# One factor of VectorE's S5 tables in PSUM, and five tables on VectorE instead of four

## The chip, the cores and the metric

The kernel runs on one core of a Trainium2 chip. The metric is the time of one execution on the device in microseconds, the median of several runs. The work is spread over TensorE (matrix products), VectorE, ScalarE, GpSimd and SyncE; the last issues most of the DMA transfers. ScalarE and GpSimd issue transfers on queues of their own.

## The reference, cut to what matters

The program is two blocks in float32 on 256 latent and 256 context tokens of width 1024: a layer of multi-head latent attention, a layer norm, a layer with an S5 state space model, and then a second block with pooling, gating, cross attention and a feed-forward part. The change lies in the output projection of the attention layer:

```
y_lat, y_ctx = _mla_mixer(h_lat, h_ctx, ...)       # ends with  ... @ mla_w_out
x   = _layernorm(DEEPNORM_ALPHA * x   + gt * y_lat,   ln_g[0], ln_b[0])
ctx = _layernorm(DEEPNORM_ALPHA * ctx + gt_c * y_ctx, ln_g[0], ln_b[0])
y_lat, _ = _s5_mixer(x_modulated, ctx_modulated, ...)
```

The S5 layer has 128 groups with 64 complex states and 16 channels each, in two directions. It is computed in chunks of eight tokens. For that it needs, for each group and direction, the products of the powers of the discretised state matrix with the input matrix (the B tables) and with the output matrix (the C tables). They depend on parameters alone, so they can be formed at any time before the S5 layer.

## The kernel before

**The tables.** The 128 groups are dealt out to 16 blocks (`NB5`) of four pairs. A block's tables are formed in two halves, one for each direction. A half is two complex products of 128 x 512 numbers, one for B and one for C, and each complex product is four multiplications, one subtraction and one addition. The result of each product goes to HBM (`spill_bm`, `spill_cp`), from where the S5 layer reads it back. For B, both factors are rows that lie in HBM and are repeated over the partitions by the load: `spill_cols` (repeated over eight powers) and `spill_pows` (repeated over sixteen channels). For C, one factor is the powers `pw` on the chip, repeated over channels by the access pattern, and the other is a small tile of C, repeated over powers. All operands lie in SBUF.

**Who forms them.** GpSimd forms 12 of the 16 tables (`N_POOL`), ten of them (`POOL_AHEAD`) during the attention layer and the output projection. It then waits until the layer norm has put out all its rows (`h_lat`, `h_ctx`), and forms the last two beside the S5 input projection. VectorE forms four (`N_DVE`) in the output projection. ScalarE issues VectorE's DMAs: `table_rows(h)` loads the two sets of rows of half h (two transfers of 512 KB, in one of four buffers), and a store of 512 KB follows each product, from two buffers (one for each direction).

**The output projection.** TensorE computes it as four units of 256 output columns; each unit takes two groups of eight weight blocks from a ring of four slots of 1 MB that SyncE fills. The units use two pairs of banks (0 to 3) in turn. Once a unit is done, VectorE adds it to the residual stream (`residual`, four operations with one operand in a bank), and only then may the unit after next use its banks (`unit_free`). The first steps of the layer norm's sums (`x_sum`) follow each residual. After the last residual TensorE computes the means (`first_layer_norm`), and after the norm the S5 input projection starts.

**The order on VectorE** is written out by hand: table 0, residual 0, table 1, residual 1, table 2, residual 2, table 3, residual 3. On ScalarE the stores stand in the order of the products, and after both stores of half h the rows of half h + 3 are asked for:

```
act.wait_ge(dve_table_set, 4 * (2 * n + d) + 4)
act.dma_start(spill_cp[N_POOL + n, :, w], ...).then_inc(dve_stored[d], 16)
if 2 * n + d + 3 < 2 * N_DVE:
    table_rows(2 * n + d + 3)
```

Before it writes an output buffer, VectorE waits for both stores of the half before last (`dve_stored[d]`, count 32 * n).

Of the kernel before, what the change touches and what calls it, by code (L numbers as in the profile page):

```python
# [7 lines left out]
ALU = mybir.AluOpType  # L8
ACT = mybir.ActivationFunctionType
# [4 lines left out]
P = 128  # L14
# [16 lines left out]
G5, CH5, ST5 = 128, 16, 64  # L31
L5 = 8
# [3 lines left out]
GP5 = G5 // 2  # L36
BLK = 4
NB5 = GP5 // BLK
# [1 line left out]
KW5 = (2 * L5 - 1) * CH5  # L40
NTAB = 4 * BLK * L5 * CH5
NBC = 4 * BLK * CH5
N_POOL = 12
POOL_AHEAD = 10
N_DVE = NB5 - N_POOL
N_TURN = 12
LAT_DVE = 5
# [108 lines left out]
def program(nc, a, out, spill_b, spill_cols, spill_pows, spill_bm, spill_cp, spill_trig, spill_k):  # L156
    ctx = ExitStack()
    with ctx:
# [3 lines left out]
        def sem(name):  # L162
            return ctx.enter_context(nc.semaphore(name))
# [10 lines left out]
        cond = sb("cond", KD, 32)  # L174
# [4 lines left out]
        pw = sb("pw", 2, NPW, P)  # L179
# [6 lines left out]
        psum = [ctx.enter_context(nc.psum_tensor(f"bank{i}", [P, 512], F32)) for i in range(8)]  # L186
# [25 lines left out]
        eps = cst[:, C_EPS:C_EPS + 1]  # L212

        at_col = {}
        for t, names in enumerate(VEC_TILES):
            n = t * P
# [55 lines left out]
        at_prob = c1.at  # L272
        cos_cat, sin_cat = c1(P), c1(P)
        c_spare = c1(N_DVE * NBC)
        c1.at += 10 * P - N_DVE * NBC
        half = NTAB // 2
        dve_rows = [[c1(2, half // 2) for _ in range(2)]]
# [33 lines left out]
        dve_bm = [after_heads(2, half // 2) for _ in range(2)]  # L311
        dve_cp = [after_heads(2, half // 2) for _ in range(2)]
        dve_tmp = [after_heads(half // 2) for _ in range(4)]
        dve_c = c_spare.rearrange("p (n z d q c) -> p n z d q c", n=N_DVE, z=2, d=2, q=BLK)
# [92 lines left out]
        xr = c3(KD, S)  # L407
# [40 lines left out]
        par_got = sem("s5_parameter_steps")  # L448
# [44 lines left out]
        gen_b_in = [sem(f"gen_b{i}_in") for i in range(2)]  # L493
        bm_stored = sem("bm_stored")
        cp_stored = sem("cp_stored")
        dve_rows_in = [sem(f"dve_rows{i}_in") for i in range(4)]
        dve_c_in = sem("dve_c_in")
        dve_table_set = sem("dve_table_set")
        dve_stored = [sem(f"dve_tables{i}_stored") for i in range(2)]
        trig_stored = [sem(f"trig{i}_stored") for i in range(3)]  # L500
        bm_in = [sem(f"bm_in{i}") for i in range(2)]
# [74 lines left out]
        n = 0  # L576
# [8 lines left out]
        n = 0  # L585
# [2 lines left out]
            n += k  # L588
        unit_at["end"] = n
        assert n % 2 == 0  # L590

        def kf_bank(b):

# [1078 lines left out]
        def _(act):  # L1672
            link = Link(act, a_link)
# [149 lines left out]
            def table_rows(h):  # L1823

                n, d = h // 2, h % 2
                w = slice(d * half, (d + 1) * half)
                to = h % 4
                act.dma_start(dve_rows[to][0].rearrange("p z r -> p (z r)"),
                              spill_cols[N_POOL + n, :, w].unsqueeze(0).to_broadcast([L5, CH5, half])).then_inc(dve_rows_in[to], 16)
                act.dma_start(dve_rows[to][1].rearrange("p z r -> p (z r)"),  # L1830
                              spill_pows[N_POOL + n, :, w].unsqueeze(1).to_broadcast([L5, CH5, half])).then_inc(dve_rows_in[to], 16)

            act.wait_ge(normed, 8)
            act.wait_ge(cols_stored, 48)
            table_rows(0)
            act.dma_start(dve_c.rearrange("p n z d q c -> p n (z d q c)"), a["s5_c"][:, N_POOL:NB5, :]).then_inc(dve_c_in, 16)
            act.wait_ge(proj_done, 1)
            product_out(0)
            project(0, 1)
# [27 lines left out]
            act.wait_ge(av_set, HEADS)  # L1867
            table_rows(1)
            table_rows(2)
            for n in range(N_DVE):  # L1870
                for d in range(2):
                    w = slice(d * half, (d + 1) * half)
                    act.wait_ge(dve_table_set, 4 * (2 * n + d) + 2)
                    act.dma_start(spill_bm[N_POOL + n, :, w], dve_bm[d].rearrange("p z r -> p (z r)")).then_inc(dve_stored[d], 16)
                    act.wait_ge(dve_table_set, 4 * (2 * n + d) + 4)
                    act.dma_start(spill_cp[N_POOL + n, :, w], dve_cp[d].rearrange("p z r -> p (z r)")).then_inc(dve_stored[d], 16)
                    if 2 * n + d + 3 < 2 * N_DVE:
                        table_rows(2 * n + d + 3)
                    if n == 2 and d == 0:
                        act.activation(cond[:, 0, 0:1], eps, ACT.Sqrt)  # L1880

            def keys_out(s):

# [214 lines left out]
            for s in range(2, 6):  # L2098
                act.wait_ge(slot_done, at + s + 1)
                for m in range(2):  # L2100
                    t = 2 * (s - 2) + m
# [124 lines left out]
        def _(dve):  # L2226
            link = Link(dve, v_link)
            tt, ts, stt = dve.tensor_tensor, dve.tensor_scalar, dve.scalar_tensor_tensor
# [28 lines left out]
            x, n, r, p, m, e = dt_t  # L2257
# [128 lines left out]
            for z in range(2):  # L2386
                for n in range(4):
                    src = bcol[:, z, n * 32:(n + 1) * 32, :].rearrange("p (b q) c -> p q b c", q=BLK)
                    o = cols_b[:, z, n].rearrange("p q (b c) -> p q b c", c=CH5)
# [27 lines left out]
            for r in range(2):  # L2417
                rows = slice(r * ROPE, (r + 1) * ROPE)
# [106 lines left out]
                        stt(out=xk, in0=bank[:, j * lo:j * lo + S], scalar=g, in1=xk, op0=ALU.mult, op1=ALU.add)\  # L2525
                            .then_inc(x_new, 1)

            def complex_product(o, xr, xi, yr, yi, free):

                v = [t if len(xr.shape) == 2 else t.rearrange("p (q i c) -> p q i c", q=BLK, c=CH5) for t in dve_tmp]  # L2530
                link.upto(0)
                link.post(tt(v[0], xr, yr, ALU.mult))
                link.post(tt(v[1], xi, yi, ALU.mult))
                link.post(tt(v[2], xi, yr, ALU.mult))
                link.post(tt(v[3], xr, yi, ALU.mult))
                if free:
                    dve.wait_ge(*free)
                link.upto(2)
                tt(o[0], v[0], v[1], ALU.subtract).then_inc(dve_table_set, 1)
                link.upto(0)  # L2540
                tt(o[1], v[2], v[3], ALU.add).then_inc(dve_table_set, 1)

            def table(n, d):

                b = N_POOL + n
                dve.wait_ge(dve_rows_in[n % 2 * 2 + d], 32 * (n // 2 + 1))
                if n or d:
                    dve.wait_ge(dve_table_set, 4 * (2 * n + d))
                rows, powers = dve_rows[n % 2 * 2 + d]
                complex_product([dve_bm[d][:, z] for z in range(2)], rows[:, 0], rows[:, 1], powers[:, 0], powers[:, 1],  # L2550
                                (dve_stored[d], 32 * n) if n else None)
                dve.wait_ge(dve_c_in, 16)
                dve.wait_ge(dve_table_set, 4 * (2 * n + d) + 2)
                dims = [P, BLK, L5, CH5]
                fwd = slice(0, L5) if d == 0 else slice(1, L5 + 1)
                pr, pi = (pw[:, z, fwd, d * GP5 + b * BLK:d * GP5 + (b + 1) * BLK].rearrange("p i q -> p q i").unsqueeze(3)
                          .to_broadcast(dims) for z in range(2))
                cr, ci = (dve_c[:, n, z, d, :, :].unsqueeze(2).to_broadcast(dims) for z in range(2))
                complex_product([dve_cp[d][:, z].rearrange("p (q i c) -> p q i c", q=BLK, c=CH5) for z in range(2)], cr, ci, pr, pi,
                                None)  # L2560

            dve.wait_ge(alpha_set, 2)
            for n in range(4):
                if n < N_DVE:
                    for d in range(2):
                        table(n, d)
                i, s = Step(n // 2, NSLOT), n % 2
                residual(i, s, 0, True, at, u0, i, i + (at + 2 * s + 2))
                dve.wait_ge(x_new, i * 2 + 4 * (s + 1))
                dve.sem_inc(unit_free[(u0 + s) % 2], 2)  # L2570
                if n < 3:
                    for lo, x in ((0, xc), (S, xl)):
                        v = x_sum[:, lo:lo + S]
                        if n == 0:
                            link.post(tt(v, x[:, 0, :], x[:, 1, :], ALU.add))
                        else:
                            link.upto(1)
                            link.post(tt(v, v, x[:, 2 * n, :], ALU.add))
                    if n:
                        for lo, x in ((0, xc), (S, xl)):  # L2580
                            v = x_sum[:, lo:lo + S]
                            link.upto(1)
                            link.post(tt(v, v, x[:, 2 * n + 1, :], ALU.add))
                    if n == 2:
                        link.upto(0)
                        dve.sem_inc(row_sum, 1)
# [212 lines left out]
            for at, (lo, hi) in enumerate(((0, 7), (7, 8))):  # L2799
                dve.wait_ge(yt_set, NB5 + at)  # L2800
                w = slice(lo, hi)
# [387 lines left out]
        def _(pool):  # L3189
            tt = pool.tensor_tensor  # L3190
# [74 lines left out]
            def tables(b):  # L3265
                for d in range(2):
                    b_table(b, d)
                    c_table(b, d)
                if b + 2 < N_POOL:
                    load_c(b + 2)  # L3270
# [8 lines left out]
            pool.tensor_scalar(xc[:, :, :], xc[:, :, :], ALPHA, None, ALU.mult).then_inc(alpha_set, 1)  # L3279
            pool.wait_ge(h_lat, KD)  # L3280
            pool.tensor_scalar(xl[:, :, :], xl[:, :, :], ALPHA, None, ALU.mult).then_inc(alpha_set, 1)
            for b in range(1, POOL_AHEAD):
                tables(b)
            pool.wait_ge(h_lat, H_DVE)
            pool.wait_ge(h_ctx, H_ACT)
            for b in range(POOL_AHEAD, N_POOL):
                tables(b)

            pool.wait_ge(slot_done, ring_at["mla_out"] + 8)
            pool.wait_ge(bm_stored, 32 * N_POOL)  # L3290
            pool.wait_ge(cp_stored, 32 * N_POOL)
# [134 lines left out]
```

## Time and profile before

| | us |
|---|---|
| median of 3 runs | 1555.17 (1548.11 to 1557.96) |
| the profiled execution, as timed | 1551.32 |
| its span in the profile | 1549.5 |
| TensorE busy | 1471.1 (95%) |
| VectorE busy | 915.7 (59%) |
| GpSimd busy | 488.3 (32%) |
| ScalarE busy | 379.5 (24%) |

The profile is one execution. Its span runs from the first to the last instruction of the program, and the time as timed is 1.8 us longer. TensorE is busy nearly throughout, so the time of another engine matters where TensorE waits for it. Start times below are microseconds from the start of the span. In a name such as `arena<-bank,arena` the left side is what is written and the right side what is read; a bank lies in PSUM, all other tiles in SBUF.

### The profile page before, as it was taken

How to read it: one execution, taken by the hardware profiler on the slowest of the kernel's cores; microseconds unless marked ns; L12 is line 12 of the kernel's file. 1: busy time of each engine (PE TensorE's matmuls, PEld its weight loads, DVE VectorE, ACT ScalarE, POOL GpSimd, SP SyncE). 2: the span in 40 equal slices, each digit the busy share in tenths (PEclk: the TensorE clock that was granted, in tenths of full speed). 3: DMA queues.
4: the chain of work that ended last, by engine and by line, in shares of the span. 5: the costliest groups of instructions: out<-in, count | busy, mean ns of one | idle time of the engine just before them, and what ended most of it. 6: DMA issues, size and time to landing. Idle time of an engine off the chain costs nothing.

```text
span 1549.5 us, 26042 instructions
## 1 busy us (share of the span) xinstructions
PE 1471.1 (95%) x10184; PEld 1093.8 (71%) x10184; DVE 915.7 (59%) x1693; ACT 379.5 (24%) x910; POOL 488.3 (32%) x462
## 2 busy tenths in 40 slices
PE   6999899999899779999888999999999999999998
PEld 3444465665544368876666888888888888888887
DVE  6947165665699989768769664542362143432374
ACT  1123333433200031235544210000121011233311
POOL 0149999999898059611110000000000000000000
PEclk9999999999999899999999999999999999999999
DMA  9688887888899626689997825252433332343530
GB/s 391 205 259 235 210 213 206 211 215 196 212 277 287 252 39 191 239 284 319 314 307 242 318 109 217 112 214 82 161 138 136 136 136 98 147 160 139 242 150 28
DMA packets 70037, 310.89 MB, mean 201 GB/s; under 512 B 15408, under 2 KB 19632, under 8 KB 45488
## 3 DMA queue, kind: packets, MB, share of 16 engines
q1 hardware_dynamic: 35456, 219.17, 39.1%
q0 software_dynamic: 26160, 65.59, 18.1%
q10 hardware_dynamic: 8320, 24.73, 4.7%
q8 instruction: 71, 1.16, 0.3%
q14 instruction: 30, 0.25, 0.0%
HBM read 263.41 MB, written 46.01 MB: 200 GB/s over the span
## 4 chain that ended last, share of the span: by engine, by line
PE 50%; DVE 2%; issue 1%; DMA 1%; ACT 1%; SPq 0%; ACTq 0%; DVEq 0%
PE bank L988 23%; PE bank L1395 11%; PE bank L1623 4%; PE bank L1280 3%; PE bank L1533 2%; PE bank L1324 2%; PE bank L1347 1%; PE bank L1300 1%; DMA arena<-in_glu 1%; PE bank L1359 1%; PE bank L1336 0%; PE bank L1583 0%; PE bank L1570 0%; PE bank L1549 0%; DVE gate L3101 0%
## 5 line engine op out<-in xcount | busy, mean ns | idle before, releaser
L988 PE MATMUL bank<-arena,ring 128*128 128x256 f32 x960 | 208.7, 379 | 0.0
L988 PEld LDWEIGHTS bank<-arena,ring 128*128 128x128 f32 x960 | 182.4, 190 | 24.8
L988 PE MATMUL bank<-gate,ring 128*128 128x256 f32 (+1 forms) x640 | 193.3, 464 | 1.1 <-DVE gate L2467 1.1
L988 PE MATMUL bank<-ht,ring 128*128 128x256 f32 (+1 forms) x544 | 175.1, 481 | 0.1
L988 PEld LDWEIGHTS bank<-gate,ring 128*128 128x128 f32 x640 | 121.4, 190 | 72.6 <-issue 62.7
L988 PEld LDWEIGHTS bank<-ht,ring 128*128 128x128 f32 x544 | 102.5, 190 | 69.8 <-issue 60.6
L1395 PE MATMUL bank<-arena 128*128 128x256 f32 x576 | 127.2, 379 | 1.7 <-DVE pw L2820 1.7
L1395 PEld LDWEIGHTS bank<-arena 128*128 128x128 f32 x576 | 108.8, 190 | 16.6 <-issue 2.1
L3078 DVE SCALAR_TENSOR_TENSOR arena<-arena,col 128x256 f32<-128x256 f32 x44 | 21.3, 484 | 86.0 <-ACTq L2156 84.3
L1280 PE MATMUL bank<-xc,ring 128*128 128x256 f32 x256 | 67.8, 400 | 2.1 <-issue 2.1
L2440 DVE TENSOR_REDUCE arena<-bank 128x1 f32<-128x256 f32 (+1 forms) x64 | 35.4, 553 | 47.9 <-PE bank L1085 25.0
L1280 PEld LDWEIGHTS bank<-xc,ring 128*128 128x128 f32 x256 | 45.5, 191 | 13.3 <-issue 8.1
L3232 POOL TENSOR_TENSOR arena<-arena 128x512 f32<-128x512 f32 x24 | 31.8, 1325 | 69.9 <-issue 58.9
L1806 ACT ACTIVATE bank<-bank,arena 128x256 f32<-128x256 f32 (+1 forms) x64 | 35.5, 555 | 63.6 <-DVE arena L2441 63.2
L1082 PE MATMUL bank<-arena 128*128 128x256 f32 (+1 forms) x128 | 48.6, 503 | 2.4 <-DVE ht L2448 2.4
L2742 DVE TENSOR_TENSOR ht<-bank,gate 128x256 f32<-128x256 f32 x64 | 26.4, 412 | 39.3 <-PE bank L1324 38.5
L1395 PE MATMUL bank<-ring,arena 128*128 128x256 f32 x192 | 44.7, 387 | 0.8 <-DVE pw L2820 0.8
L1395 PEld LDWEIGHTS bank<-ring,arena 128*128 128x128 f32 x192 | 37.1, 194 | 6.7 <-issue 1.6
L2448 DVE TENSOR_SCALAR ht<-bank,arena 128x256 f32<-128x256 f32 (+1 forms) x64 | 39.5, 617 | 2.3
L1324 PE MATMUL bank<-gate,arena 128*64 128x64 f32 x1024 | 35.5, 229 | 5.1 <-issue 5.1
L1082 PEld LDWEIGHTS bank<-arena 128*128 128x128 f32 x128 | 24.0, 194 | 22.4 <-issue 21.0
L2820 DVE TENSOR_TENSOR arena<-bank,arena 128x256 f32<-128x256 f32 x32 | 12.8, 422 | 42.6 <-PE bank L1395 42.6
(484 smaller groups left out, 2757.6 us busy)
## 6 DMA issues: line engine op xcount, KB each, us to landing
ring<-in_w_up SPq DMA_DIRECT2D x22, 1024.0 KB, 4.7
ring<-in_mod_tail SPq DMA_DIRECT2D x16, 1024.0 KB, 7.1
arena<-s_b_powers SPq DMA_DIRECT2D x16, 1024.0 KB, 9.7
ring<-in_glu SPq DMA_DIRECT2D x16, 1024.0 KB, 7.5
arena<-in_glu SPq DMA_DIRECT2D x16, 1024.0 KB, 9.1
arena<-s_b_rows POOLq DMA_DIRECT2D x24, 512.0 KB, 11.2
arena<-s_power_rows POOLq DMA_DIRECT2D x24, 512.0 KB, 11.7
s_b_powers<-arena POOLq DMA_DIRECT2D x24, 512.0 KB, 4.9
```

The source lines that it names most:

```text
L988: mm = pe.matmul(psum[2 * (u % 2) + m][:, 0:mv.free_size()], ring[:, sl, k, m * P:(m + 1) * P], mv, start=(kg == 0 and k == 0), stop=(kg = ...
L1082: pe.matmul(psum[2 + t][:, 0:w], qh[e][:, t * P:(t + 1) * P], ckv[:, 0:w], start=True, stop=False)
L1280: mm = pe.matmul(psum[2][:, 0:S], ring[:, s % 2, k, t % 2 * P:(t % 2 + 1) * P], h_s5[:, k, :], start=(k == 0), stop=(k == KD - 1), skip_gr ...
L1324: mm = pe.matmul(psum[4 + z][g * ST5:(g + 1) * ST5, (d * BLK + q) * NC5:(d * BLK + q + 1) * NC5], bm[b % 2][:, d, z, q, g * ST5:(g + 1) * ...
L1395: mm = pe.matmul(psum[bank][:, 0:MT2], lhs[:, k, :], rhs[:, k, :], start=(first and k == 0), stop=(last and k == 7), skip_group_check=True)
L1533: mm = pe.matmul(psum[2 * ((u0 + s) % 2) + m][:, 0:MT2], mem_t[:, k, m * P:(m + 1) * P], ring[:, sl, k, :], start=(k == 0), stop=(k == KD ...
L1623: mm = pe.matmul(psum[bank][:, 0:MT2], lhs[:, k, :], rhs(k), start=(first and k == 0), stop=(last and k == KH - 1), skip_group_check=True)
L1806: act.activation(psum[2 + t][:, 0:w], psum[2 + t][:, 0:w], ACT.Exp, bias=sm[:, e, 1, t:t + 1], scale=SM_SCALE, accum_out=sm[:, e, 2, t:t + ...
L2440: link(dve.tensor_reduce(sm[:, e, 0, t:t + 1], psum[2 + t][:, 0:w], AX.X, ALU.max))
L2448: ts(prob[e][:, t, 0:w], psum[2 + t][:, 0:w], sm[:, e, 3, t:t + 1], None, ALU.mult).then_inc(prob_set, 1)
L2742: link.post(tt(p[:, :, :, w], x[:, :, :, w], c, ALU.mult))
L3232: step(tt(v1, br, pr, ALU.mult))
```

## The change

ScalarE copies one factor of each of VectorE's products into two PSUM banks (real and imaginary part) ahead of the product: for B the rows from `spill_cols`, for C the repeated powers. The B products use banks 4 and 5, the C products banks 6 and 7. Each of VectorE's six operations of a complex product then has one operand in a bank and one in SBUF; two of the four multiplications write their result over the factor in the bank. VectorE forms five tables instead of four, GpSimd eleven instead of twelve, and GpSimd forms all of them without the wait for the layer norm. The order on VectorE becomes: tables 0 and 1, residual 0, tables 2 and 3, residual 1, table 4, residual 2, residual 3. ScalarE asks for the rows of half h + 3 after both stores of half h and after the copies for half h + 1.

```diff
-N_POOL = 12
-POOL_AHEAD = 10
+N_POOL = 11
...
+        def factor_bank(q):
+
+            return psum[4 + 2 * (q % 2)], psum[5 + 2 * (q % 2)]
...
+            def rows_to_psum(h):
+
+                act.wait_ge(*rows_in(h))
+                for z in range(2):
+                    act.copy(factor_bank(2 * h)[z][:, :], dve_rows[h % 4][0][:, z]).then_inc(factor_set, 1)
+
+            def powers_to_psum(h):
+
+                n, d = h // 2, h % 2
+                for z in range(2):
+                    act.copy(factor_bank(2 * h + 1)[z][:, :].rearrange("p (q i c) -> p q i c", q=BLK, c=CH5),
+                             c_powers(N_POOL + n, d, z)).then_inc(factor_set, 1)
+
+            act.wait_ge(par_got, 7)
+            rows_to_psum(0)
+            powers_to_psum(0)
+            for h in range(2 * N_DVE):
+                n, d = h // 2, h % 2
+                w = slice(d * half, (d + 1) * half)
+                act.wait_ge(dve_table_set, 4 * h + 2)
+                act.dma_start(spill_bm[N_POOL + n, :, w], dve_bm[d].rearrange("p z r -> p (z r)")).then_inc(dve_stored[d], 16)
+                if h + 1 < 2 * N_DVE:
+                    rows_to_psum(h + 1)
+                act.wait_ge(dve_table_set, 4 * h + 4)
+                act.dma_start(spill_cp[N_POOL + n, :, w], dve_cp[d].rearrange("p z r -> p (z r)")).then_inc(dve_stored[d], 16)
+                if h + 1 < 2 * N_DVE:
+                    powers_to_psum(h + 1)
+                if h + 3 < 2 * N_DVE:
+                    table_rows(h + 3)
+            act.activation(cond[:, 0, 0:1], eps, ACT.Sqrt)
...
+            def complex_product(q, o, yr, yi, free):
+
+                shaped = [t if len(yr.shape) == 2 else t.rearrange("p (q i c) -> p q i c", q=BLK, c=CH5)
+                          for t in (*(x[:, :] for x in factor_bank(q)), *dve_tmp[2 * (q % 2):2 * (q % 2) + 2])]
+                xr, xi, v0, v1 = shaped
+                dve.wait_ge(factor_set, 2 * q + 2)
+                if q > 1:
+                    dve.wait_ge(dve_table_set, 2 * q - 2)
+                link.post(tt(v0, xr, yr, ALU.mult))
+                link.post(tt(v1, xi, yr, ALU.mult))
+                link.upto(1)
+                link.post(tt(xr, xr, yi, ALU.mult))
+                link.upto(1)
+                link.post(tt(xi, xi, yi, ALU.mult))
+                if free:
+                    dve.wait_ge(*free)
+                link.upto(1)
+                tt(o[1], v1, xr, ALU.add).then_inc(dve_table_set, 1)
+                link.upto(0)
+                tt(o[0], v0, xi, ALU.subtract).then_inc(dve_table_set, 1)
...
+            tables_ahead = [(0, 1), (2, 3), (4,), ()]
             dve.wait_ge(alpha_set, 2)
             for n in range(4):
-                if n < N_DVE:
+                for t in tables_ahead[n]:
                     for d in range(2):
-                        table(n, d)
+                        table(t, d)
                 i, s = Step(n // 2, NSLOT), n % 2
                 residual(i, s, 0, True, at, u0, i, i + (at + 2 * s + 2))
...
-            for b in range(1, POOL_AHEAD):
+            for b in range(1, N_POOL):
                 tables(b)
             pool.wait_ge(h_lat, H_DVE)
             pool.wait_ge(h_ctx, H_ACT)
-            for b in range(POOL_AHEAD, N_POOL):
-                tables(b)
-
```

The load of the C tile is counted on the semaphore of the first rows, and ScalarE's activation that loads the square root's table moves from the middle of the loop to its end.

## Rows read from the trace of the kernel before

**Rows 1.** Busy time by stage: length, each engine's us (instructions), PEclk, DMA share, GB/s.
```profile
418.00:500.00 82.00, 82.00 (x192) 36.32 (x192) 80.82 (x66) 0.00 (x0) 74.91 (x63) 1.00 0.92 275
500.00:528.00 28.00, 28.00 (x66) 12.35 (x66) 26.33 (x47) 1.49 (x2) 0.50 (x1) 1.00 0.83 301
528.00:554.00 26.00, 13.58 (x44) 10.03 (x43) 22.96 (x35) 8.24 (x14) 0.00 (x0) 0.80 0.25 94
...
641.00:659.00 18.00, 18.00 (x102) 15.52 (x104) 9.87 (x19) 5.05 (x11) 7.25 (x6) 1.00 0.86 345
```

**Rows 2.** Timeline of TensorE: start, us, line, xcount, [idle before <- what ended it].
```profile
417.74 110.13 PE L988 MATMUL bank<-gate,ring 128*128 128x512 f32 x256 [1.15 <-DVE gate L2467]
...
534.70 1.22 PE L1169 MATMUL bank<-xc,avg_d 128*128 128x256 f32 x2 [5.97 <-DVE xl L2525]
...
581.11 1.97 PE L1212 MATMUL bank<-cst,arena 128*128 128x128 f32 x8 [4.98 <-DVE arena L2667]
```

**Rows 3.** VectorE's groups, 418 to 500, GpSimd working: xcount | busy us, mean ns.
```profile
L2541 DVE TENSOR_TENSOR arena<-arena 128x512 f32<-128x512 f32 x8 | 13.2, 1646 | 0.0
...
L2525 DVE SCALAR_TENSOR_TENSOR xc<-bank,mod,xc 128x256 f32<-128x256 f32 x4 | 1.9, 471 | 0.0
```

**Rows 4.** VectorE's groups, 500 to 535, GpSimd idle.
```profile
L2541 DVE TENSOR_TENSOR arena<-arena 128x512 f32<-128x512 f32 x8 | 5.5, 684 | 0.0
...
L2525 DVE SCALAR_TENSOR_TENSOR xc<-bank,mod,xc 128x256 f32<-128x256 f32 x4 | 1.9, 474 | 0.0
```

**Rows 5.** VectorE's groups, 559 to 641, GpSimd working again.
```profile
L2667 DVE TENSOR_TENSOR arena<-bank,arena 128x512 f32<-128x512 f32 x10 | 6.6, 683 | 0.1
...
L2667 DVE TENSOR_TENSOR arena<-arena,gate 128x512 f32<-128x512 f32 x3 | 4.6, 1549 | 0.3
```

**Rows 6.** Timeline of VectorE: first operations of halves 4, 5 and 7.
```profile
499.41 0.69 DVE L2532 TENSOR_TENSOR arena<-arena 128x512 f32<-128x512 f32 x1
...
507.00 0.69 DVE L2532 TENSOR_TENSOR arena<-arena 128x512 f32<-128x512 f32 x1
...
526.29 0.69 DVE L2532 TENSOR_TENSOR arena<-ht 128x512 f32<-128x512 f32 x1 [0.89 <-DMA ht<-s_power_rows]
```

**Rows 7.** Timeline of ScalarE: issues of row loads and a store, and later copies.
```profile
507.30 0.60 ACTq L1828 DMA_DIRECT2D ht<-s_b_rows  x1
507.93 0.58 ACTq L1830 DMA_DIRECT2D ht<-s_power_rows  x1
...
510.73 0.32 ACTq L1874 DMA_DIRECT2D s_b_powers<-arena  x1
...
652.50 1.14 ACT L1953 COPY gate<-arena 128x512 f32<-128x512 f32 x2 [0.17 <-ACT arena L1964]
...
673.15 1.11 ACT L1949 COPY ht<-r 128x496 f32<-128x496 f32 x2
```

**Rows 8.** DMA, 418 to 500: queue packets, MB, share; issues with median us to landing.
```profile
q10 hardware_dynamic: 2405, 9.09, 34.0%
...
s_c_powers<-arena ACTq DMA_DIRECT2D x4, 512.0 KB, 15.2
```

**Rows 9.** DMA, 500 to 527.
```profile
q10 hardware_dynamic: 1324, 4.93, 47.0%
...
s_c_powers<-arena ACTq DMA_DIRECT2D x3, 512.0 KB, 11.3
```

**Rows 10.** Timeline of GpSimd: ends of its 19th and 20th half, and the first operation after.
```profile
478.65 0.63 POOL L3262 DMA_DIRECT2D s_c_powers<-arena  x1 [0.30 <-POOL arena L3261]
...
499.30 0.63 POOL L3262 DMA_DIRECT2D s_c_powers<-arena  x1 [0.30 <-POOL arena L3261]
...
559.40 2.32 POOL L3232 TENSOR_TENSOR arena<-arena 128x512 f32<-128x512 f32 x1 [58.90 <-issue]
```

**Rows 11.** Busy time in two stretches of 5 us; the granted clock is the third from last.
```profile
535.00:540.00 5.00, 3.48 (x8) 2.22 (x7) 4.67 (x7) 0.00 (x0) 0.00 (x0) 0.50 0.20 80
540.00:545.00 5.00, 4.26 (x13) 3.56 (x14) 4.21 (x8) 4.81 (x8) 0.00 (x0) 0.64 0.00 0
```

More of the change, by code:

```diff
@@ L274, in program @@
         c_spare = c1(N_DVE * NBC)
+        assert N_DVE * NBC <= 10 * P
         c1.at += 10 * P - N_DVE * NBC
@@ L495, in program @@
         cp_stored = sem("cp_stored")
-        dve_rows_in = [sem(f"dve_rows{i}_in") for i in range(4)]
-        dve_c_in = sem("dve_c_in")
+        dve_rows_in = [sem("dve_rows0_and_c_in")] + [sem(f"dve_rows{i}_in") for i in range(1, 4)]
         dve_table_set = sem("dve_table_set")
+        factor_set = sem("table_factors_in_psum")
         dve_stored = [sem(f"dve_tables{i}_stored") for i in range(2)]
@@ L590, in program, with rows_in, c_powers @@
         assert n % 2 == 0
+        def factor_bank(q):
+            return psum[4 + 2 * (q % 2)], psum[5 + 2 * (q % 2)]
+        def rows_in(h):
+            return dve_rows_in[h % 4], 32 * (h // 4 + 1) + (16 if h % 4 == 0 else 0)
+        def c_powers(b, d, z):
+            fwd = slice(0, L5) if d == 0 else slice(1, L5 + 1)
+            return pw[:, z, fwd, d * GP5 + b * BLK:d * GP5 + (b + 1) * BLK].rearrange("p i q -> p q i").unsqueeze(3)\
+                .to_broadcast([P, BLK, L5, CH5])
         def kf_bank(b):
@@ L1835, in _ @@
             table_rows(0)
-            act.dma_start(dve_c.rearrange("p n z d q c -> p n (z d q c)"), a["s5_c"][:, N_POOL:NB5, :]).then_inc(dve_c_in, 16)
+            act.dma_start(dve_c.rearrange("p n z d q c -> p n (z d q c)"), a["s5_c"][:, N_POOL:NB5, :])\
+                .then_inc(dve_rows_in[0], 16)
             act.wait_ge(proj_done, 1)
@@ L1869, in _ @@
             table_rows(2)
[L1870 to L1880, printed above, removed]
+            def rows_to_psum(h):
[24 more added lines that the diff above has]
+            act.activation(cond[:, 0, 0:1], eps, ACT.Sqrt)
             def keys_out(s):
@@ L2526, in residual @@
                             .then_inc(x_new, 1)
[L2528 to L2535, printed above, removed]
+            def complex_product(q, o, yr, yi, free):
[11 more added lines that the diff above has]
+                link.post(tt(xi, xi, yi, ALU.mult))
@@ L2536, in complex_product @@
                 if free:
                     dve.wait_ge(*free)
-                link.upto(2)
-                tt(o[0], v[0], v[1], ALU.subtract).then_inc(dve_table_set, 1)
+                link.upto(1)
+                tt(o[1], v1, xr, ALU.add).then_inc(dve_table_set, 1)
                 link.upto(0)
-                tt(o[1], v[2], v[3], ALU.add).then_inc(dve_table_set, 1)
+                tt(o[0], v0, xi, ALU.subtract).then_inc(dve_table_set, 1)
             def table(n, d):
-                b = N_POOL + n
@@ L2546, in table @@
[L2546 to L2550, printed above, removed]
-                                (dve_stored[d], 32 * n) if n else None)
-                dve.wait_ge(dve_c_in, 16)
-                dve.wait_ge(dve_table_set, 4 * (2 * n + d) + 2)
@@ L2554, in table @@
[L2554 to L2560, printed above, removed]
+                h = 2 * n + d
@@ new lines, in table @@
+                dve.wait_ge(*rows_in(h))
+                powers = dve_rows[h % 4][1]
+                complex_product(2 * h, [dve_bm[d][:, z] for z in range(2)], powers[:, 0], powers[:, 1],
+                                (dve_stored[d], 32 * n) if n else None)
+                cr, ci = (dve_c[:, n, z, d, :, :].unsqueeze(2).to_broadcast([P, BLK, L5, CH5]) for z in range(2))
+                complex_product(2 * h + 1, [dve_cp[d][:, z].rearrange("p (q i c) -> p q i c", q=BLK, c=CH5) for z in range(2)],
+                                cr, ci, None)
```

## The prediction

> **What bounds the kernel now.** TensorE is busy for 95% of the span, so time is won or lost only where TensorE stands still or is made to. The busy time by stage comes first [rows 1]: the output projection (418 to 528) keeps TensorE full, and the layer norm behind it does not. Then TensorE in order of time [rows 2]: the 256 matmuls of the projection run without a gap from 417.74 for 110.13 us, 27.5 us for each of the four units. The next one that needs VectorE's last residual starts at 534.70, after 5.97 us of waiting for it, and a stall of 4.98 us stands in the S5 input projection at 581.11. So in this stretch some 7 us between the projection and the norm, and some 5 us later, are to be had, and 110 us stand to be lost.
>
> VectorE in the projection: the same add of 128x512 takes 1646 ns while GpSimd computes [rows 3] and 684 ns once GpSimd has stopped [rows 4]. A residual, with one operand in a bank, takes 471 and 474 ns, the same in both. The comparison is repeated later beside a working GpSimd [rows 5]: 683 ns with one operand in PSUM, 1549 ns with both in SBUF. This is what the change is built on, and the rows bear it out.
>
> The last view is the one that decides: the DMA queues. From 418 to 500 the engines are 92% busy [rows 1], and ScalarE's queue (q10), which carries VectorE's tables, moves 9.09 MB in 82 us, 111 GB/s; from 500 to 527, with GpSimd's row loads gone, 4.93 MB in 27 us, 183 GB/s [rows 8, 9]. A 512 KB store on this queue takes 15.2 us to land in the first stretch and 11.3 us in the second: it stands behind others all the time. The clearest row is the load of the seventh half's powers, issued at 507.93 [rows 7]: VectorE waits for it until 526.29 [rows 6], 18.4 us, with GpSimd idle.
>
> **The change, part by part.** I number VectorE's halves (one table, one direction) 0 to 7 before, 0 to 9 after.
>
> VectorE's arithmetic: twelve operations a half before and after, each now with one operand in PSUM. A half that met no contention took 507.00 - 499.41 = 7.6 us [rows 6]; the contended rows of 1.6 us make some 18. The price is the PSUM row, 683 ns [rows 5], so 7.6 us a half and 76 us for ten, inside the 110 us of the projection. No row shows VectorE writing a bank as two of the products now do; between 0 and some 0.1 us each, I take 0.
>
> ScalarE's copies: four of 128x512 a half. Its copies of this size take 0.55 to 0.57 us, a repeated source among them [rows 7]: 2.3 us a half and 1.8 us of issues (0.60, 0.58 and twice 0.32), under 7.6; ScalarE did no arithmetic here before [rows 1]. The first product starts some 2 us later, since the copies stand behind four DMA issues: free, as unit 0 ends only at 445.
>
> The DMAs: a half moves two row loads and two stores of 128 x 1024 numbers, 0.524 MB each, 2.10 MB in all; neither their form nor their order on the queue changes, and there are ten halves instead of eight. The code fixes who waits: VectorE forms tables 0 and 1, then residual 0, tables 2 and 3, then residual 1, and TensorE's unit 3 needs the banks that residual 1 frees. Half 7 can't end before the rows of halves 1 to 7 (7 x 1.05 MB) and the stores of halves 0 to 5 (6 x 1.05 MB, since the output buffers are two) have landed: 13.6 MB. At the rates of before that is 9.09 MB by 500 and 4.54 MB at 183 GB/s, so 524.8. Two adds and the second product follow (1.3 + 3.6 us), then the residual (1.7 us): 531.4. For TensorE to run on, it had to be 500.3.
>
> On top of that: GpSimd's eleventh table now stores 2.1 MB in this window, at the 300 GB/s of rows 1 up to 7 us of everybody's time; TensorE's standstill holds back two weight units of 1.05 MB that SyncE loaded there before, up to 7 us the other way. I set these against each other.
>
> New waits: ScalarE waits for rows h+1 before it stores the second product of half h and before it asks for rows h+3, so these two stand behind a load. The queue then still holds two stores and a pair of rows, so I expect it not to run dry; if it does, 2 us in each of six halves. Between 0 and 12 us, I take 3.6. So unit 3 starts at 535 instead of 500.3.
>
> [...]
>
> [...] It ends at 535 + 27.5 + 3 = 565.5. Residual 3 then follows at once: two of its 0.47 us steps [rows 4] and the norm's matmul starts at 566.4 instead of 534.70, **31.7 us later**. Table 4 (halves 8 and 9) needs 4.2 MB more, 23 us at 183 GB/s, so some 555: hidden under unit 3.
>
> GpSimd: it stood still for 58.9 us before 559.40 and then formed two tables beside the S5 input projection [rows 10]. Now one table, two halves of 20.6 us, follows at once: done near 541, ahead of the norm at 566. After the norm VectorE is alone: its SBUF adds there took 1549 ns beside GpSimd, and TensorE's stall of 4.98 us sits behind one of them. I take **4 us** back (0 to 5.8). SyncE's wait for the stores of GpSimd's last table goes, but TensorE is busy 18 of 18 us there [rows 1], so nothing for that. The moved square-root table load and the merged semaphore cost nothing: ScalarE waits there anyway.
>
> Sum: 31.7 - 4 = **+27.7 us** on the profiled execution's 1551.3, so 1579. That execution lies 3.9 us under the median of the three runs (1555.17); from the median it is 1583. I forecast **1580**.
>
> **The rivals.** *The queue was never a ceiling.* VectorE was busy 80.8 of 82 us up to 500 [rows 1], so it never waited for data then, and 2.10 MB every 18 us is 117 GB/s: what the queue moved may be only what was asked. Then unit 3 is not held, the 5.97 us before the norm shrink to 1, and with the 4 us later the time is 1551.3 - 9 = 1542. It decides at one point: the 13.6 MB have to land by 493, at 182 GB/s beside GpSimd's loads. Against it stand the 15 us to land and the wait at 526.29 with GpSimd already idle. Chance 0.15.
>
> *The queue gains halfway.* GpSimd's last row loads are issued half a cycle before 499.30 [rows 10], near 490, and SyncE holds back; at a mean 150 GB/s the 13.6 MB land at 509, residual 1 is through at 515.6, unit 3 (with 2 us of clock) ends at 545, the norm's matmul is 11 us late: +7, 1558. Chance 0.13.
>
> *A bank does not relieve VectorE* for products that write a bank or read a repeated operand. Then a half stays at 18 us, eight of them from 421 and a residual end at 567, and unit 3 at 597: +60, 1611. Against it: 683 and 471 ns. Chance 0.04.
>
> **The numbers.** The forecast, that the DMA queue holds residual 1 and TensorE with it, has 0.68. Its bounds: the faster rate from 490, SyncE's 3.5 us in its favour and no lost waits put unit 3 at 524, and with no clock lost and 5.8 us back later that is +11.5, 1563; the slower rate until 512 and the full 12 us of waits put it at 548, and with 4.3 us of clock and nothing back that is +46, 1597. With the halfway case these hold some 0.75, so the range goes down to the first rival: 1541 to 1597. About 1% is what a measurement of this kernel can tell from no change: 1539.6 to 1570.7. Faster 0.04 (the edge of the first rival); same 0.26 (the rest of it, the halfway case, the forecast's lower edge); slower 0.70.
>
> **What the profile after would show.** Right: VectorE's products near 0.68 us beside a working GpSimd; VectorE idle for much of 440 to 540, and that idle time ended by loads or by ScalarE's copies; the projection's matmuls in two pieces with a gap of about 35 us before the last quarter, ended by the residual; stores on ScalarE's queue still 10 us and more from issue to landing; no stall of 5 us in the S5 input projection. Wrong: the 256 matmuls without a gap and the norm's matmul some 2 us behind them (the first rival), or products at 1.6 us (the last). What would mislead me most is a queue that serves a deeper backlog faster than these rates.

## The result, and the profile after

The changed kernel takes 1581.95 us (median of 4 runs, 1580.16 to 1591.76) against 1556.57 of the kernel before (4 runs): a ratio of 1.0191, 95% interval 1.0153 to 1.0230. It is slower by some 25 us; 1580 was forecast. The profiled execution is one of 1580.38 us with a span of 1578.6 us, 29.1 us above that of before.

Busy time by stage comes first again; the columns are those of [rows 1].

```profile
418.00:500.00 82.00, 78.81 (x184) 34.69 (x184) 43.53 (x71) 10.72 (x20) 68.07 (x65) 1.00 0.92 286
500.00:528.00 28.00, 4.36 (x11) 1.62 (x9) 14.53 (x24) 5.42 (x11) 24.01 (x22) 0.66 0.76 288
528.00:566.00 38.00, 28.90 (x61) 12.70 (x62) 27.62 (x52) 6.86 (x12) 5.56 (x6) 0.80 0.51 207
```

Up to 500 VectorE is busy 43.5 us where it was 80.8, and still its half 7 starts no earlier (528.06 below, 526.29 in [rows 6]). The DMA share is the same 0.92. Between 500 and 528 TensorE works 4.4 us of 28. Its timeline shows where it stands (compare [rows 2]):

```profile
419.39 55.20 PE L1002 MATMUL bank<-gate,ring 128*128 128x512 f32 x128 [1.15 <-DVE gate L2502]
476.63 27.73 PE L1002 MATMUL bank<-gate,ring 128*128 128x512 f32 x64 [2.04 <-DVEq L2604]
537.10 30.68 PE L1002 MATMUL bank<-gate,ring 128*128 128x512 f32 x64 [32.74 <-DVEq L2604]
568.75 0.70 PE L1183 MATMUL bank<-xc,avg_d 128*128 128x256 f32 x2
...
589.02 9.74 PE L1208 MATMUL bank<-ring,ht 128*128 128x256 f32 x32 [4.19 <-DVE ht L2274]
...
614.16 1.09 PE L1226 MATMUL bank<-cst,arena 128*128 128x128 f32 x8 [1.58 <-DVE arena L2701]
```

The last quarter of the projection waits 32.74 us for a signal on VectorE's sequencer, the one that follows residual 1. The later stall of 4.98 us has shrunk to 1.58. What VectorE did meanwhile, in its timeline (first operations of halves 2, 3, 5 and 7, an add of half 3, and residual 1):

```profile
445.91 0.69 DVE L2571 TENSOR_TENSOR arena<-bank,ht 128x512 f32<-128x512 f32 x1 [5.94 <-issue]
...
464.01 0.69 DVE L2571 TENSOR_TENSOR arena<-bank,ht 128x512 f32<-128x512 f32 x1 [9.80 <-issue]
...
470.08 0.69 DVE L2580 TENSOR_TENSOR arena<-arena,bank 128x512 f32<-128x512 f32 x1 [3.57 <-DMA s_c_powers<-arena]
...
506.09 0.69 DVE L2571 TENSOR_TENSOR arena<-bank,arena 128x512 f32<-128x512 f32 x1 [11.20 <-issue]
...
528.06 0.69 DVE L2571 TENSOR_TENSOR arena<-bank,ht 128x512 f32<-128x512 f32 x1 [1.40 <-issue]
...
535.24 0.48 DVE L2560 SCALAR_TENSOR_TENSOR xc<-bank,mod,xc 128x256 f32<-128x256 f32 x1
```

Every product takes 0.68 to 0.69 us beside a working GpSimd, those that write a bank too (groups of 418 to 500: busy us, mean ns, idle before):

```profile
L2580 DVE TENSOR_TENSOR arena<-arena,bank 128x512 f32<-128x512 f32 x10 | 6.8, 681 | 4.5 <-DMA s_c_powers<-arena 4.5
L2576 DVE TENSOR_TENSOR bank<-bank,arena 128x512 f32<-128x512 f32 x8 | 5.5, 690 | 0.0
```

A half is 7.2 us of work (half 7 runs from 528.06 to residual 1 at 535.24), but the halves begin 9 to 24 us apart. "Issue" ends most of the waits: the profile names no releaser there. One has to follow it to ScalarE, whose copies VectorE waits for. ScalarE's timeline, around its copies for halves 3 and 4:

```profile
462.82 0.59 ACT L1890 COPY bank<-ht 128x512 f32<-128x512 f32 x1 [15.96 <-DMA ht<-s_power_rows]
462.82 0.33 ACTq L1910 DMA_DIRECT2D s_c_powers<-arena  x1
...
486.43 0.59 ACT L1890 COPY bank<-arena 128x512 f32<-128x512 f32 x1 [21.47 <-DMA arena<-s_power_rows]
486.44 0.33 ACTq L1910 DMA_DIRECT2D s_c_powers<-arena  x1
```

ScalarE stands 16 and 21 us for a load of rows; from 415 to 600 all its waits of this kind come to 103 us in nine:

```profile
ACT bank L1890 <- DMA arena<-s_power_rows: 58.6, 5, 21.5
...
ACT bank L1890 <- DMA ht<-s_power_rows: 44.7, 4, 16.0
```

So the chain is: load on ScalarE's queue, copy, VectorE's half, residual 1, TensorE. The queue from 418 to 500 (packets, MB, share; and a store's median us to landing), against [rows 8]:

```profile
q10 hardware_dynamic: 2365, 8.90, 33.1%
...
s_c_powers<-arena ACTq DMA_DIRECT2D x4, 512.0 KB, 23.6
```

and from 500 to 527, against [rows 9]:

```profile
q10 hardware_dynamic: 1273, 4.77, 44.4%
...
s_c_powers<-arena ACTq DMA_DIRECT2D x3, 512.0 KB, 11.1
```

VectorE could take far more than before, and the queue brings no more: 8.90 / 82 = 109 GB/s (before 111) and 4.77 / 27 = 177 GB/s (before 183). By 527 that is 8.90 + 4.77 = 13.67 MB, and half 7 starts at 528.06; 13.6 MB was what the prediction said had to land.

### The profile page after: what moved, and what is told of

It reads as the page before. It is cut to its first block, busy times and chain, and to the rows that moved or that the text cites. A ratio compares the mean times of both kernels' runs of the same rounds, so it can differ in the third digit from the quotient of the medians.

```text
span 1578.6 us, 26083 instructions
## 1 busy us (share of the span) xinstructions
PE 1474.6 (93%) x10184; PEld 1095.3 (69%) x10184; DVE 861.2 (55%) x1717; ACT 401.5 (25%) x950; POOL 435.3 (28%) x429
## 3 DMA queue, kind: packets, MB, share of 16 engines
q0 software_dynamic: 24448, 61.26, 15.8%
## 4 chain that ended last, share of the span: by engine, by line
PE 49%; DVE 2%; issue 1%; DMA 1%; ACT 1%; SPq 0%; ACTq 0%; DVEq 0%
PE bank L1002 22%; PE bank L1409 11%; PE bank L1637 4%; PE bank L1294 3%; PE bank L1338 2%; PE bank L1547 2%; PE bank L1361 1%; PE bank L1314 1%; DMA arena<-in_glu 1%; PE bank L1373 1%; PE bank L1597 0%; PE bank L1350 0%; PE bank L1584 0%; PE bank L1563 0%; DVE gate L3135 0%
## 5 line engine op out<-in xcount | busy, mean ns | idle before, releaser
L1002 PE MATMUL bank<-gate,ring 128*128 128x256 f32 (+1 forms) x640 | 196.8, 470 | 35.9 <-DVEq L2604 34.8
L1338 PEld LDWEIGHTS bank<-gate,arena 128*64 128x64 f32 x1024 | 33.6, 143 | 9.1 <-issue 8.7
L3326 POOL TENSOR_TENSOR gate<-cst,dcol 32x64 f32<-32x64 f32 x16 | 5.9, 371 | 114.7 <-ACT arena L2009 114.6
```

The lines of the kernel that those rows point to most:

```text
L1002: mm = pe.matmul(psum[2 * (u % 2) + m][:, 0:mv.free_size()], ring[:, sl, k, m * P:(m + 1) * P], mv, start=(kg == 0 and k == 0), stop=(kg = ...
L1338: mm = pe.matmul(psum[4 + z][g * ST5:(g + 1) * ST5, (d * BLK + q) * NC5:(d * BLK + q + 1) * NC5], bm[b % 2][:, d, z, q, g * ST5:(g + 1) * ...
```

## The experiments

Two sets were run, each on one chip with the kernel before beside it: the first four kernels below (before: 1551.06 us, 24 runs), then the last four (1553.28 us, 23 runs). The table has what is used below: start of the projection's last quarter where it was held, start of the norm's matmul on the residual (`bank<-xc,avg_d`), and what ScalarE's queue moved from 418 to 500. The row "after" is the result above; the changed kernel itself was not run again in these sets.

| kernel | ratio to before (95%) | last quarter | norm's matmul | MB |
|---|---|---|---|---|
| before | 1 | not held | 534.70 | 9.09 |
| after | 1.0191 (1.0153 to 1.0230) | 537.10 | 568.75 | 8.90 |
| psum_alone | 1.0028 (0.9997 to 1.0059) | not held | 536.92 | 9.20 |
| a_order | 1.0167 (1.0133 to 1.0201) | not held | 558.79 | 9.69 |
| a_spread_act | 1.0031 (1.0009 to 1.0053) | 519.28 | 549.53 | 12.63 |
| a_spread_both | 0.9962 (0.9931 to 0.9994) | 507.81 | 539.02 | 14.60 |
| a_ask_first | 1.0175 (1.0126 to 1.0224) | 545.70 | 576.33 | 8.38 |
| a_spread_order | 0.9930 (0.9901 to 0.9959) | not held | 531.40 | 12.93 |
| psum_spread | 0.9941 (0.9916 to 0.9966) | not held | 529.61 | 13.63 |
| b_spread_both | 0.9945 (0.9923 to 0.9968) | not held | 531.01 | 9.84 |

**psum_alone: the factor in PSUM, without the rest.** Four tables on VectorE, twelve on GpSimd, in the order of before.

```diff
-N_POOL = 11
+N_POOL = 12
+POOL_AHEAD = 10
...
-            tables_ahead = [(0, 1), (2, 3), (4,), ()]
+            tables_ahead = [(0,), (1,), (2,), (3,)]
```

> One part of the change alone: VectorE's factors in PSUM, but four tables on VectorE and twelve on GpSimd, ten of them ahead of the norm and two behind it, and one table ahead of each residual, as before; the sums over rows 0 to 5 go to TensorE after table 3 instead of before it, since its bank is one of the factors'. Theory: VectorE's faster products are worth nothing, because half 7 ends where the queue lets it, near 535 as before: norm's matmul at 536 to 539 against 534.7, nothing gained later, 0.999 to 1.004 of the kernel before. Rival (the queue moved before what VectorE asked for, and would move more): halves of 7.6 us, half 7 done near 500, norm's matmul at 530, 0.996 of the kernel before.

```profile
417.98 110.13 PE L1003 MATMUL bank<-gate,ring 128*128 128x512 f32 x256 [1.15 <-DVE gate L2503]
535.02 2.07 PE L1180 MATMUL bank<-arena,avg_d 128*128 128x512 f32 x2 [6.92 <-DVEq L2604]
```

VectorE is busy 49.3 us from 418 to 500 instead of 80.8, and nothing is gained: its last half starts at 528.82, where it started at 526.29 [rows 6]. The 31 us became waits of ScalarE for rows, up to 19.0 us each. VectorE's arithmetic and the queue were two bounds of nearly the same length; taking one away shows the other.

**a_order: which residual pays.** The changed kernel with residual 1 behind table 1; only residual 3 stands behind table 4, and the norm's row sums are signalled after it.

```diff
-            tables_ahead = [(0, 1), (2, 3), (4,), ()]
+            tables_ahead = [(0,), (1,), (2, 3), (4,)]
```

> The changed kernel with another order on VectorE: table 0, residual 0, table 1, residual 1, tables 2 and 3, residual 2, table 4, residual 3; the sums over rows 0 to 5 go to TensorE after table 4. Theory: residual 1 comes after half 3 (475), so the projection runs without a hold to 528, but the norm now waits for table 4, whose last half the queue lets end near 553: norm's matmul at 556 to 559 instead of 568.75, time 1567 to 1572, still slower than before. Rival (the loss is a property of the order alone, and the tables could be ready by 528): 1541 to 1550.

```profile
419.16 111.83 PE L1002 MATMUL bank<-gate,ring 128*128 128x512 f32 x256 [1.15 <-DVE gate L2502]
556.89 2.07 PE L1179 MATMUL bank<-arena,avg_d 128*128 128x512 f32 x2 [25.91 <-DVEq L2603]
```

The projection runs without a gap, and the wait of 32.74 us becomes one of 25.91 us ahead of the norm. The norm's matmul is 21.9 us behind that of psum_alone. Two halves more are 4.2 MB, at 177 GB/s 23.7 us: behind this order the fifth table costs about what its bytes cost on the queue. In the order of the change it costs more, since the norm's matmul stands another 10.0 us later there. The time, 1574.92, lies somewhat above the range given.

**a_spread_act and a_spread_both: the same bytes in another partition order.** The sixteen channels are put outermost instead of the eight powers, in the row loads and, to match, in the B stores: on ScalarE's queue alone, and on GpSimd's as well. The lines shown are those of ScalarE; loads and stores were changed together, so the runs don't separate them.

```diff
-  spill_cols[N_POOL + n, :, w].unsqueeze(0).to_broadcast([L5, CH5, half])
+  spill_cols[N_POOL + n, :, w].unsqueeze(1).to_broadcast([CH5, L5, half])
...
-  spill_pows[N_POOL + n, :, w].unsqueeze(1).to_broadcast([L5, CH5, half])
+  spill_pows[N_POOL + n, :, w].unsqueeze(0).to_broadcast([CH5, L5, half])
...
-  act.dma_start(spill_bm[N_POOL + n, :, w], ...)
+  act.dma_start(spill_bm[N_POOL + n, :, w].rearrange("(i c) r -> c i r", c=CH5), ...)
```

> The changed kernel, with the partitions of VectorE's B tables in the order (channel, power) instead of (power, channel), so that the repeat or the rows that stand outermost in ScalarE's row loads are sixteen and not eight; bytes, number of transfers and results are the same. [...] Rival V (the sixteen engines are full with the total traffic, 92% busy, and only bytes count): no change, 1577 to 1584. Rival O (ScalarE's new wait ahead of its requests makes the transfers late, not the queue): each wait is for a load, so a faster load shortens it too; 1550 to 1565.

> As the run before, and GpSimd's row loads and B stores in the same order as well. [...] Rival V: 1577 to 1584.

Queue and last quarter, ScalarE's transfers alone:

```profile
q10 hardware_dynamic: 3459, 12.63, 49.0%
```

```profile
519.28 29.28 PE L1002 MATMUL bank<-gate,ring 128*128 128x512 f32 x64 [15.37 <-DVEq L2604]
```

and with GpSimd's too:

```profile
q10 hardware_dynamic: 4003, 14.60, 53.6%
```

```profile
507.81 30.24 PE L1002 MATMUL bank<-gate,ring 128*128 128x512 f32 x64 [7.54 <-DVEq L2604]
```

The queue goes from 109 to 154 and 178 GB/s, and the wait of the last quarter from 32.74 to 15.37 and 7.54 us. Nothing else differs between these kernels and the changed one, so the form of the transfers caused 1.6% and then 2.3% of the time. My estimates ahead of the runs were 1549 to 1554 with the last quarter near 508 for a_spread_act, and 1540 to 1546 with no hold for a_spread_both; the first took the queue to be 1.5 times as fast up to 500 (163 GB/s instead of 108.5), a factor that no run shows. What came was 154 / 109 = 1.41. Of a_spread_both the profiled execution (1556.75 us) is the slowest of nine; its time is judged by the median, 1545.6. That lies in my range, but the hold was there in this execution (7.54 us). a_spread_act fell short with 1556.96 us and its last quarter at 519.28, and its trace shows VectorE held by its own stores as well (11.5 us in six waits), which I had not counted.

The packets of the traces differ too. ScalarE's queue over the whole execution, changed kernel and a_spread_act (packets, MB, share):

```profile
q10 hardware_dynamic: 9440, 29.05, 5.3%
```

```profile
q10 hardware_dynamic: 9600, 29.05, 5.6%
```

The bytes are the same, and 160 packets of four bytes have come, eight for each of the twenty row loads: where ScalarE's first pair of them and a load of C run alone on the queue, from 180 to 200 us, there are 32 such packets in the changed kernel and 48 in a_spread_act. And counted every 0.05 us from 418 to 500, the packets under way on all queues are never fewer than eight in either the changed kernel or a_spread_both, but fewer than sixteen in 29% of the instants in the first and in 1% in the second. From each of GpSimd's loads the edit takes 128 packets of four bytes instead (24448 packets on its queue before the edit, 18816 behind it). No trace names the DMA engine of a packet, and no run separates these differences, so why the queue is faster in the new form isn't shown; measured are its 109, 154 and 178 GB/s.

**a_ask_first: ScalarE's new wait.** The second store and the request for rows h + 3 go ahead of the wait for rows h + 1.

```diff
-                if h + 1 < 2 * N_DVE:
-                    rows_to_psum(h + 1)
                 act.wait_ge(dve_table_set, 4 * h + 4)
                 act.dma_start(spill_cp[N_POOL + n, :, w], ...)
-                if h + 1 < 2 * N_DVE:
-                    powers_to_psum(h + 1)
                 if h + 3 < 2 * N_DVE:
                     table_rows(h + 3)
+                if h + 1 < 2 * N_DVE:
+                    rows_to_psum(h + 1)
+                    powers_to_psum(h + 1)
```

> The changed kernel with ScalarE's order altered: it stores the second product of half h and asks for the rows of half h + 3 before it waits for the rows of half h + 1 and copies them. My theory (the queue is at its rate and never dry, so the order of asking moves little): the last quarter starts within 4 us of 537.1, ratio 1.016 to 1.022. Rival (the new wait on ScalarE starves the queue): the last quarter starts at 527 or earlier, ratio 1.013 or below.

```profile
493.04 30.41 PE L1002 MATMUL bank<-gate,ring 128*128 128x512 f32 x64 [18.82 <-DVEq L2603]
545.70 29.67 PE L1002 MATMUL bank<-gate,ring 128*128 128x512 f32 x64 [22.25 <-DVEq L2603]
```

The rival's signs did not come: no start at 527 or earlier, and the ratio is that of the change, though its interval reaches down to 1.013. But my position missed too: in this execution (span 1591.8 us, one of the longer of its six) the third quarter is held 18.82 us and the last starts at 545.70, outside the 4 us. ScalarE's timeline shows why the run tests less than it was meant to: two issues of row loads, and the copies behind them:

```profile
447.29 11.50 ACTq L1844 DMA_DIRECT2D arena<-s_power_rows  x1
458.83 1.11 ACT L1890 COPY bank<-ht 128x512 f32<-128x512 f32 x2 [21.21 <-issue]
...
474.43 8.42 ACTq L1844 DMA_DIRECT2D arena<-s_power_rows  x1
482.90 1.11 ACT L1890 COPY bank<-ht 128x512 f32<-128x512 f32 x2 [21.92 <-issue]
```

In the changed kernel such an issue mostly takes 0.58 us, at most 3.00. With the request ahead of the copies, the copies of halves 2 and 3 stood behind these two, and VectorE with them; so the rows of half 5 were asked for at 472.37, where the changed kernel asked at 463.24, and the queue moved 8.38 MB, not more. Why the two issues took so long stays open. The packets of the changed kernel answer the rival more directly: from 418 to 500 its queue has no packet under way in 7% of the instants, against 5.5% in the kernel before. It was hardly starved.

**a_spread_order: both fixes.** The transfers of a_spread_both and the order of a_order.

> [...] My theory (the queue sets when the tables end, and the order decides which residual pays for it): all 256 matmuls of the projection run without a gap; VectorE ends table 4 near 526 to 530, as it ended its tables at 526.4 with the changed order of the earlier spread kernel, so the norm's matmul starts near 530 to 533 against 534.70 in the kernel before, and with the 5.5 us that the S5 input projection gave back after the change the time is 7 to 10 us below the kernel before: ratio 0.9935 to 0.9955. Rival (the held quarter was cheap, and what is left over is clock or something else): no better than the spread kernel with the change's order, 0.996 or above.

```profile
418.40 111.83 PE L1002 MATMUL bank<-gate,ring 128*128 128x512 f32 x256 [1.15 <-DVE gate L2502]
531.40 0.70 PE L1183 MATMUL bank<-xc,avg_d 128*128 128x256 f32 x2 [0.32 <-DVE xl L2560]
...
575.65 1.09 PE L1226 MATMUL bank<-cst,arena 128*128 128x128 f32 x8 [1.58 <-DVE arena L2701]
```

The projection waits for no table any more, and the norm hardly: 0.32 us, where it was 5.97. At 1543.55 us it is the lowest median of all, 0.7% below before and just under the range that I gave. a_order, the same program with the old transfers, took 1574.92.

**psum_spread and b_spread_both: what the rest of the change adds to this.** The new form of the transfers in psum_alone, and in the kernel before with nothing else changed.

> Spread transfers on both queues and a factor in PSUM, but four tables on VectorE and twelve on GpSimd, in the order of the kernel before. My theory: eight halves at 7.2 us are no longer held by loads at 150 to 180 GB/s, so all tables end before TensorE's last quarter does, and the norm's matmul stands about 1 to 2 us behind the last matmul of the projection (529 to 531 against 534.70); the stall of 5 us in the S5 input projection stays, since GpSimd still forms two tables there. Ratio 0.996 to 0.998. If the fifth table is worth its 5 us, this kernel is 3 to 5 us slower than the one with five tables, spread transfers and the other order. Rival (the division gives nothing): the two are equal.

> The kernel before with nothing changed but the partition order of the tables' loads and stores on both queues. My theory: with both operands in SBUF VectorE is held by its own arithmetic beside GpSimd (1.6 us an operation) until 500, so a faster queue gains only at the last half's wait: norm's matmul 531 to 535 against 534.70, ratio 0.997 to 1.000. Rival (the form of the transfers alone is the gain, and the factor in PSUM and the division add nothing): 0.996 or below, as the spread kernel of the change.

First psum_spread, then b_spread_both:

```profile
529.61 0.70 PE L1184 MATMUL bank<-xc,avg_d 128*128 128x256 f32 x2
...
576.10 1.82 PE L1227 MATMUL bank<-cst,arena 128*128 128x128 f32 x8 [4.92 <-DVE arena L2702]
```

```profile
417.16 111.83 PE L988 MATMUL bank<-gate,ring 128*128 128x512 f32 x256 [1.15 <-DVE gate L2467]
531.01 0.70 PE L1169 MATMUL bank<-xc,avg_d 128*128 128x256 f32 x2 [1.17 <-DVE xl L2525]
...
579.66 1.97 PE L1212 MATMUL bank<-cst,arena 128*128 128x128 f32 x8 [3.99 <-DVE arena L2667]
```

The norm's matmul of psum_spread came where I expected it and the stall stayed; its ratio, 0.9941, is better than the 0.996 to 0.998 given, and it equals that of a_spread_order, as its rival said. My theory fell on b_spread_both: the form of the transfers alone brings 0.9945, the rival's number, with both operands still in SBUF and VectorE still busy 80.88 of 82 us up to 500.

Its norm's matmul moves by 3.7 us, and VectorE's timeline shows how. Before, VectorE waited for a load only once in this stretch, 0.89 us ahead of the last half [rows 6]; that wait is gone. The other 2.8 us are there at the start of half 4, 496.60 where it was 499.41 (1.3 of them already at the first half): GpSimd ends its twentieth half at 493.05 instead of 499.30 [rows 10], and from then on VectorE's operations are short (0.69 us at 496.60). GpSimd's last store and VectorE's half 4:

```profile
493.05 0.62 POOL L3262 DMA_DIRECT2D s_c_powers<-arena  x1 [0.30 <-POOL arena L3261]
```

```profile
496.60 0.69 DVE L2532 TENSOR_TENSOR arena<-arena 128x512 f32<-128x512 f32 x1
```

The three kernels with both queues spread and no held quarter, 1543.55, 1543.70 and 1546.24, have overlapping intervals. Set against each other directly, b_spread_both lies 2.7 us above a_spread_order (0.3 to 5.9, an estimate by resampling their runs) and 2.5 us above psum_spread (-0.7 to 5.1). So what the factor in PSUM and the division add to the new form is at most some 0.4%, and at the edge of what these runs can tell. The traces show what the division is worth: the stall of 4 to 5 us is 1.58 where GpSimd has no table left, and the first matmul after the S5 input projection starts at 650.13 in a_spread_order against 653.31 in psum_spread. These 3 us don't show in the medians. Nor is all of b_spread_both's 7 us accounted for: that later matmul moves by only 1.7 us (656.91 against 658.60), in an execution that is the slowest of its twelve.

## Why the prediction was right, point by point

**What it rests on held.** The products take 683 ns or so with one operand in a bank, the queue sets residual 1, and TensorE waits for it. The first rival (the queue was never a ceiling) is refuted by the rate: with VectorE asking as fast as it could the queue moved 109 GB/s, and in another form 178. The second (a gain halfway) fell with the rates around 500: the queue moved 1.09 MB from 490 to 500, 1.07 from 500 to 510 and 2.12 from 510 to 520, so the faster stretch began later than in the forecast and not earlier. The third (a bank doesn't relieve VectorE) fell with 681 to 692 ns.

**A reading that was wrong.** "VectorE waits for it until 526.29, 18.4 us" is no wait: VectorE worked on halves 5 and 6 and on residual 2 meanwhile and stood 0.89 us ahead of half 7 [rows 6]; from 500 to 528 it was busy 26.33 of 28 us [rows 1]. The 18.4 us are only the time from the load's issue to its use. So the argument against the first rival that named this wait didn't hold; what was left against it was the time of the stores to landing, and the run decided.

**The terms.** Unit 3 started at 537.10 (535 forecast) and lasted 30.68 us, 3.2 above the 27.5 (3 forecast). No run shows the 3 us that the sum puts down for the clock, nor the 2 and 4.3 us in the halfway rival and the upper bound: they were my estimates. What the run showed in their place is the 3.2 us, with a granted clock of 0.50 from 535 to 540 and 0.69 from 540 to 545, then 1.00, where the two stretches of [rows 11] had 0.50 and 0.64 behind the norm's wait. The norm's matmul came at 568.75 (566.4): 34.05 us late instead of 31.7. The S5 input projection, up to the first matmul behind it, took 99.61 us against 105.12: 5.5 us back instead of 4, of which the shorter stall is 3.4.

```profile
688.63 1.08 PE L1314 MATMUL bank<-arena 128*32 128x128 f32 x32
```

The norm itself, from that matmul to the S5 input's first, took 20.27 us instead of 18.78, a loss that I had not counted, and 0.9 us came back in all that follows. 34.05 + 1.49 - 5.51 - 0.93 = 29.1, against 27.7.

**Where a term was mis-sized.** The rows of half 7 were there at 526.87, when ScalarE copies them, 2.1 us after the 524.8 of the sum. From there to unit 3 I had counted 6.6 us (two adds, the second product, the residual) and 3.6 us for ScalarE's new waits; it took 10.2 us, since the whole half of 7.2 us now follows the copy of 1.2, and then the residual. So the 3.6 us were spent, but not on what I named: that this part came out is luck. The queue, which I had expected not to run dry, hardly did. GpSimd's eleventh table ended at 533.58, not near 541. The third quarter was held 2.04 us by residual 0 behind four halves, which I had not foreseen; the hold of the last quarter covered it.

**The step that the experiments corrected** isn't in the sum but in the reading of before: "VectorE's arithmetic is contended" was taken as what the change could win, if the queue allowed. With the queue relieved, b_spread_both shows only 1.17 us of waiting left ahead of the norm with the contended arithmetic in place. The factor in PSUM had next to nothing to win in this stretch as long as TensorE's projection ends at 528.

## What to carry to other kernels

Where an engine is busy 98% of a stretch, look how close the next bound is before relieving it: here the DMA queue behind VectorE needed the same time, so 31 us of VectorE were worth nothing (1.0028), and work moved to VectorE because it had become free cost its bytes at the queue's rate (in a_order 21.9 us, and 4.2 MB at 177 GB/s are 23.7). Before counting on a queue, add up what must land by the moment that TensorE needs the result, and compare the queue's GB/s with that of the same bytes in another partition order. An order that puts a residual behind two tables should be tried against one that doesn't, since here it only moved a wait as long as the tables were late: 32.74 us ahead of the last quarter in the changed kernel, 25.91 us ahead of the norm in a_order.

## What the runs showed of the hardware

- The same 128 x 1024 loads, with a dimension of sixteen outermost instead of one of eight (and B stores to match), raised ScalarE's queue from 109 to 154 GB/s, and to 178 GB/s when GpSimd's loads were changed too.
- The share of busy DMA time was 0.92 in both the kernel before (275 GB/s in all) and the changed one (286), and 1.02 with both queues spread (350 GB/s in all), from 418 to 500: here a share of 0.92 didn't mean that the bytes were at their limit. The packets under way were fewer than sixteen in 29% of the instants in the changed kernel and in 1% in a_spread_both.
- In the changed kernel VectorE's operations with one factor in a bank took 681 to 692 ns beside GpSimd (690 where they wrote a bank), and ScalarE's copies of 128x512 into a bank 577 to 591 ns.
